# Second mixer: gate projection as seven 256-column products per panel, sums on VectorE, in four pieces over heads 3 to 7

## What was changed

Each gate panel is multiplied by the seven-product scheme over the 256 tokens. Its seven products fill four banks: C (products 1 and 2), A (5 and 6), B (3 and 7), D (4). C and A stand beside head 3, B and D beside head 4; for the second panel heads 6 and 7. Nothing stands beside heads 2, 5 and 8 any more. VectorE makes four differences of the input once (after head 1), four sums of each weight panel (after heads 2 and 5), and seven adds of each panel's products (after heads 4 and 7). ScalarE copies product 1 and takes one Silu of 128 x 1024 for each panel, in place, in head 5 and head 8, instead of four Silus of 128 x 512 straight from PSUM.

```diff
@@ -167,8 +167,9 @@
 BESIDE0 = {0: [("v", 1, 0)], 1: [("v", 1, 1)], 2: [("v", 1, 2)], 3: [("v", 1, 3)], 4: [("o", 1, 0)], 5: [("o", 1, 1)],
            6: [("o", 1, 2)]}
 BEHIND0 = [("o", 1, 3)]
-BESIDE1 = {0: [("kv", 6)], 1: [("kv", 7)], 2: [("g", 0, 2)], 4: [("g", 0, 3)], 6: [("g", 1, 2)],
-           8: [("g", 1, 3)]}
+BESIDE1 = {0: [("kv", 6)], 1: [("kv", 7)], 3: [("gs", 0, "CA")], 4: [("gs", 0, "BD")], 6: [("gs", 1, "CA")],
+           7: [("gs", 1, "BD")]}
+GATE_PRODUCTS = {"A": (5, 6), "B": (3, 7), "C": (1, 2), "D": (4,)}
 
 
 def streams_of(layer):
@@ -233,7 +234,10 @@
         if h < HEADS:
             mix1 += [("s", h, 0), ("s", h, 1)]
         for key in BESIDE1.get(h, ()):
-            mix1 += half_panel("kv", key[1]) if key[0] == "kv" else [key] + [R] * (key[2] == 3)
+            if key[0] == "kv":
+                mix1 += half_panel("kv", key[1])
+            else:
+                mix1 += [("gs", key[1], name) for name in key[2]] + [R] * (key[2] == "BD")
         if h:
             mix1 += [("o", h - 1)]
     mix1 += [("yT", m) for m in range(4)]
@@ -401,9 +405,14 @@
         n = i // 2 - 2
         return view(rv[:, 2 * s + i % 2, HALF * n:HALF * n + HALF], 2, 2, P)[:, :, h, :]
 
+    ht_ctx, ht_lat = (view(ht[:, :], KT, 2, SEQ)[:, :, s, :] for s in (CTX, LAT))
+
     def as_tile(i, a):
         return a if i < 4 else view(a, 2, P)
 
+    gs_left = {5: ht_ctx[:, 0:4, :], 6: ht_ctx[:, 4:8, :], 3: view(lnp[:, 1, :], 4, SEQ)}
+    gs_right = {m: view(S["spare"][:, HALF * i:HALF * i + HALF], 4, P) for i, m in enumerate((5, 6, 7, 4))}
+    gs_middle = [arena[:, a:a + SEQ] for a in (15104, 16128, 14848)]
     rsq = view(arena[:, 15360:15872], TT, 2, DV)
     logg, logg_t, mean = st[:, 80:96], st[:, 96:112], st[:, 128:144]
     mean_th, var_th = view(mean, TT, HEADS), view(st[:, 112:128], TT, HEADS)
@@ -418,7 +427,8 @@
              "kt_ready", "final_ready", "inv_ready", "half_ready", "tile_squares", "tile_ms", "tile_rms", "tile_inv",
              "tile_xh", "rtc_ready", "hT_sums_ready", "kv_sums_ready", "kv_first_ready", "h0_sums_ready",
              "qk_sums_ready", "qk_first_ready", "first_row_ready", "ctx_xh_ready",
-             "lat_weighted", "key_swapped")
+             "lat_weighted", "key_swapped", "gs_sums_ready", "gx_sums_ready", "gs_first_ready", "gs_raw_ready",
+             "gs_gate_ready")
     Q = {n: sem(n) for n in names}
     gb_in = sem("gb_in")
     mods_rows = S["mods_rows"]
@@ -542,7 +552,7 @@
         pool.wait_ge(pe_done, banks.full("mix1", ("hT", CTX, 3)))
         pool.dma_start(arena[:, 12288:14848], K["ret"]).then_inc(Q["ret_loaded"], 16)
         pool.dma_start(arena[:, 14848:15360], K["rope"]).then_inc(Q["ret_loaded"], 16)
-        pool.wait_ge(pe_done, banks.full("mix1", ("g", 1, 3)))
+        pool.wait_ge(pe_done, banks.full("mix1", ("gs", 1, "D")))
         pool.dma_start(gb[:, LAT, :], mods_rows[1, 0:1, 0:D].to_broadcast([P, D])).then_inc(gb_in, 16)
         pool.wait_ge(pe_done, banks.full("exp1", ("g", 1)))
         pool.dma_start(c[:, 0, :], I["final_norm_g_2"].rearrange("(a d) -> a d", a=1).to_broadcast([P, D])
@@ -654,11 +664,33 @@
                         last.then_inc(pe_done, 1)
                 last.then_inc(pe_done, 1)
 
+        def gate_products(n, names):
+
+            if names == "CA":
+                state["gs"] = panel(0, HALF)
+            w = state["gs"].rearrange("p k (u r n) -> p k u r n", u=2, r=2)
+            for name in names:
+                bank = open_bank(pe, "mix1", ("gs", n, name))
+                for j, c in enumerate(GATE_PRODUCTS[name]):
+                    if c in (5, 6, 3, 7):
+                        pe.wait_ge(Q["gs_sums_ready"], 4 * n + {5: 1, 6: 2, 3: 3, 7: 4}[c])
+                    if n == 0 and c in (5, 6, 7, 4):
+                        pe.wait_ge(Q["gx_sums_ready"], {5: 1, 6: 2, 7: 3, 4: 4}[c])
+                    for k in range(4):
+                        left = gs_left[c][:, k, :] if c in gs_left else w[:, 4 * (c in (2, 4)) + k, :, int(c in (4, 7)), :]
+                        a = P * (c == 3)
+                        right = gs_right[c][:, k, :] if c in gs_right else ht_lat[:, 4 * (c in (2, 3)) + k, a:a + P]
+                        last = mm(bank[:, SEQ * j:SEQ * j + SEQ], right, left, start=k == 0, stop=k == 3)
+                last.then_inc(pe_done, 1)
+
         def beside(stage, keys):
 
             for key in keys:
                 if key[0] == "kv":
                     key_value(key[1])
+                    continue
+                if key[0] == "gs":
+                    gate_products(key[1], key[2])
                     continue
                 if key[2] == (2 if key[0] == "g" else 0):
                     state["beside"] = panel(0, HALF)
@@ -1286,8 +1318,16 @@
         act.wait_ge(Q["ret_loaded"], 32)
         act.wait_ge(pe_done, banks.full("mix1", ("kv", 5, "D")))
 
-        def ret_gate(n, t):
-            take("mix1", ("g", n, t), rg[:, t - 2, HALF * n:HALF * n + HALF], ACT.Silu)
+        def gate_first(n):
+
+            bank, _ = full_bank(act, "mix1", ("gs", n, "C"))
+            A(gs_middle[0], bank[:, 0:SEQ], ACT.Copy).then_inc(Q["gs_first_ready"], 1)
+
+        def ret_gate(n):
+
+            act.wait_ge(Q["gs_raw_ready"], n + 1)
+            half = rg[:, :, HALF * n:HALF * n + HALF]
+            A(half, half, ACT.Silu).then_inc(Q["gs_gate_ready"], 1)
 
         for h in range(HEADS + 1):
             if h < HEADS:
@@ -1303,8 +1343,10 @@
             for key in BESIDE1.get(h, ()):
                 if key[0] == "kv":
                     first_product(key[1])
-                else:
-                    ret_gate(*key[1:])
+                elif key[2] == "CA":
+                    gate_first(key[1])
+            if h in (5, 8):
+                ret_gate(h // 8)
             if h:
                 bank, freed = full_bank(act, "mix1", ("o", h - 1))
                 A(ry[:, :, DV * (h - 1):DV * h], view(bank[:, 0:SEQ], TT, DV), ACT.Copy).then_inc(freed, 1)
@@ -1970,8 +2012,7 @@
 
             if n == 0:
                 dve.wait_ge(Q["gain_loaded"], 32)
-            for t in range(TT):
-                wait_emptied(dve, "mix1", ("g", n, 2 + t))
+            dve.wait_ge(Q["gs_gate_ready"], n + 1)
             half = slice(HALF * n, HALF * n + HALF)
             for t in range(TT):
                 ins = TTo(rg[:, t, half], rg[:, t, half], lnp[:, 0, half], ALU.mult)
@@ -1981,6 +2022,62 @@
 
             half = slice(HALF * n, HALF * n + HALF)
             TTo(ry[:, :, half], ry[:, :, half], rg[:, :, half], ALU.mult).then_inc(Q["og_ready"], 1)
+
+        def gate_sums(n):
+
+            n_panel = banks.stage_panels["mix1"][0] + 6 + n
+            dve.wait_ge(panel_in[n_panel % RING], 32 * (n_panel // RING + 1))
+            if n:
+                dve.wait_ge(pe_done, banks.full("mix1", ("gs", 0, "B")))
+            else:
+                dve.wait_ge(pe_done, banks.full("mix1", ("kv", 7, "D")))
+            w = view(ring[:, n_panel % RING, :], KT, 2, 2, P)
+            a11, a21, a12, a22 = (w[:, 4 * c:4 * c + 4, :, r, :] for c in range(2) for r in range(2))
+            s1, s2, s4 = (view4(gs_left[m]) for m in (5, 6, 3))
+            TTo(s1, a21, a22, ALU.add).then_inc(Q["gs_sums_ready"], 1)
+            dve.wait_ge(Q["gs_sums_ready"], 4 * n + 1)
+            TTo(s2, s1, a11, ALU.subtract).then_inc(Q["gs_sums_ready"], 1)
+            dve.wait_ge(Q["gs_sums_ready"], 4 * n + 2)
+            TTo(s4, a12, s2, ALU.subtract).then_inc(Q["gs_sums_ready"], 1)
+            TTo(a21, a11, a21, ALU.subtract).then_inc(Q["gs_sums_ready"], 1)
+
+        def view4(a):
+
+            return a.rearrange("p k (u n) -> p k u n", u=2)
+
+        def gate_input_sums():
+
+            dve.wait_ge(pe_done, banks.full("mix1", ("kv", 7, "D")))
+            b11, b12, b21, b22 = (ht_lat[:, 4 * r:4 * r + 4, P * c:P * c + P] for r in range(2) for c in range(2))
+            for n, (out, in0, in1) in enumerate(((gs_right[5], b12, b11), (gs_right[6], b22, gs_right[5]),
+                                                 (gs_right[7], b22, b12), (gs_right[4], gs_right[6], b21))):
+                TTo(out, in0, in1, ALU.subtract).then_inc(Q["gx_sums_ready"], 1)
+                dve.wait_ge(Q["gx_sums_ready"], n + 1)
+
+        def gate_parts(n):
+
+            dve.wait_ge(Q["gs_first_ready"], n + 1)
+            part, freed = {}, {}
+            for name in "CABD":
+                bank, freed[name] = full_bank(dve, "mix1", ("gs", n, name))
+                for j, m in enumerate(GATE_PRODUCTS[name]):
+                    part[m] = view(bank[:, SEQ * j:SEQ * j + SEQ], 2, P)
+            one, sum_16, sum_167 = (view(a, 2, P) for a in gs_middle)
+
+            def gate_tile(r, t):
+                return view(rg[:, t, HALF * n:HALF * n + HALF], 2, 2, P)[:, :, r, :]
+
+            step(TTo(sum_16, one, part[6], ALU.add))
+            step(TTo(sum_167, sum_16, part[7], ALU.add))
+            TTo(gate_tile(1, 1), sum_167, part[5], ALU.add)
```

(14 more changed lines are left out.)

## The program it belongs to

```python
def retention_mixer(h_ctx, h_lat, w_in, decay_logit, gn_g, w_out, need_ctx_out):
    n = B_HEADS * B_DK                     # 8 heads of 128
    def project(h, angles):
        p = h @ w_in                       # 256 x 1024 by 1024 x 4096
        ...
        g = p[..., 3 * n:]                 # the gate: 1024 columns
        ...
    def finish(y, g):
        ...                                # mean and variance of each head
        y = ((y - mu) * lax.rsqrt(var + EPS)).reshape(b_, t_, h_ * d_) * gn_g.astype(f32)
        y = y * jax.nn.silu(g.astype(f32))
        return y.astype(g.dtype) @ w_out
    out_ctx = finish(y_ctx, g_ctx) if need_ctx_out else None
    return out_ctx, finish(y_lat, g_lat)
```

## The kernel as it stood

| what | value |
|---|---|
| time, median of 3 runs | 2449.61 us (2446.12 to 2451.15) |
| span of the profiled execution | 2448.4 us |
| PE busy | 2302.1 us, 94% |
| VectorE (DVE) busy | 1230.4 us, 50% |
| ScalarE (ACT) busy | 402.9 us, 16% |
| bytes read from HBM | 655.12 MB |

### Its profile

One profiled execution on the slowest core, in us unless ns is written; L12 is line 12 of the kernel. 1 busy time (PEld: TensorE's weight loads), 2 busy tenths in 40 slices (PEclk: granted clock), 3 DMA queues, 4 the chain that ended last, 5 costly groups with the idle time before them and its releaser, 6 DMA issues. The chain is left out here.

```text
span 2448.4 us, 31994 instructions
## 1 busy us (share of the span) xinstructions
PE 2302.1 (94%) x13618; PEld 1477.8 (60%) x13618; DVE 1230.4 (50%) x2141; ACT 402.9 (16%) x885; POOL 38.6 (2%) x69
## 2 busy tenths in 40 slices
PE   8999999999999999999999998898899999988887
PEld 8898799499987994746644433333488543222222
DVE  7987777689877876935633221212265631111111
ACT  1221100002211010215621100000232420000001
POOL 0000000000000010000000000000000000000000
PEclk9999999999999999999999999999999999999999
DMA  9655765476557664512228999999941299999997
GB/s 325 241 166 197 229 211 213 158 258 241 172 190 247 201 227 143 212 45 52 93 110 349 421 429 427 427 427 428 404 150 35 94 359 416 428 427 428 428 428 321
DMA packets 170128, 658.43 MB, mean 269 GB/s; under 512 B 8551, under 2 KB 56163, under 8 KB 145411
## 3 DMA queue, kind: packets, MB, share of 16 engines
q1 hardware_dynamic: 164304, 639.66, 67.0%
q0 software_dynamic: 5312, 16.57, 2.2%
q10 hardware_dynamic: 370, 0.15, 0.0%
HBM read 655.12 MB, written 1.23 MB: 268 GB/s over the span
## 5 line engine op out<-in xcount | busy, mean ns | idle before, releaser
L881 PE MATMUL psum<-ring,arena 128*64 128x512 f32 (+2 forms) x2036 | 437.6, 583 | 56.1 <-DMA ring<-in_moe_w_up 35.3
L881 PEld LDWEIGHTS psum<-ring,arena 128*64 128x64 f32 (+1 forms) x2036 | 128.3, 123 | 338.8 <-issue 301.1
L912 PE MATMUL psum<-ring,lnp 128*32 128x512 f32 (+1 forms) x988 | 223.4, 598 | 35.2 <-DMA ring<-in_moe_w_down 34.9
L1806 DVE TENSOR_TENSOR lnp<-arena,psum 128x512 f32<-128x512 f32 (+2 forms) x32 | 33.8, 1056 | 411.5 <-PE psum L881 403.4
L1816 DVE TENSOR_TENSOR arena<-psum,spare 32x512 f32<-32x512 f32 x96 | 65.8, 686 | 230.3 <-PE psum L912 229.4
L2496 PE MATMUL psum<-ht,ring 128*128 128x128 f32 x1472 | 174.7, 277 | 2.5 <-DMA ring<-in_w_in 2.5
L912 PEld LDWEIGHTS psum<-ring,lnp 128*32 128x32 f32 (+1 forms) x988 | 63.7, 123 | 187.4 <-issue 149.7
L2496 PEld LDWEIGHTS psum<-ht,ring 128*128 128x128 f32 x1472 | 169.6, 193 | 6.3 <-issue 6.3
L580 PE MATMUL psum<-ring,ht 128*128 128x512 f32 x320 | 140.0, 594 | 0.0
L1227 ACT ACTIVATE lnp<-psum 128x512 f32<-128x512 f32 (+1 forms) x32 | 15.7, 490 | 625.6 <-PE psum L842 620.0
L2930 DVE SCALAR_TENSOR_TENSOR spare<-ring,arena,spare 128x512 f32<-128x512 f32 x168 | 113.8, 745 | 0.0
(11 more groups left out here) (555 smaller groups left out, 3278.1 us busy)
## 6 DMA issues: line engine op xcount, KB each, us to landing
ring<-in_moe_w_gate SPq DMA_DIRECT2D x62, 2048.0 KB
ring<-in_moe_w_up SPq DMA_DIRECT2D x61, 2048.0 KB
ring<-in_moe_w_down SPq DMA_DIRECT2D x57, 2048.0 KB
ring<-in_w_in SPq DMA_DIRECT2D x51, 1024.0 KB, 9.0
ring<-in_ada_w SPq DMA_DIRECT2D x48, 1024.0 KB
ring<-in_w_ffn_gate SPq DMA_DIRECT2D x22, 1024.0 KB
ring<-in_w_ffn_up SPq DMA_DIRECT2D x22, 1024.0 KB
ring<-in_w_ffn_down SPq DMA_DIRECT2D x20, 1024.0 KB
```

The lines of the kernel that those rows point to most:

```text
L881: last = mm(bank[w * j:w * j + w, 0:cols], (x_last if layer else x_four)[:, k, e % 4, :], row[:, cols * j:cols * j + cols], start=k == 0, ...
L912: last = mm(bank[w * j:w * j + w, :], hidT[:, e % 2, a:a + w], row[:, HALF * j:HALF * j + HALF], start=f == 0, stop=f == KT - 1)
L1806: TTo(view(hid_e[r, e % 2, 0:4 * c], 4, c), view(sil_e[r, e % 2, 0:4 * c], c, 4).rearrange("p c i -> p i c"), view(bank[r, 0:4 * c], c, 4) ...
```

## Measured

About level: a run takes 0.15% more time than it did.

The changed kernel takes 2453.54 us (median of 14 runs, 2450.74 to 2456.07), the kernel before 2449.58 us in the same session (14 runs, 2446.12 to 2453.41). The ratio is 1.0015, 95% interval 1.0008 to 1.0022: slower by about 3.7 us (the medians differ by 4.0), 0.5 us beside the predicted 2453.0. The profiled execution has a span of 2451.5 us.

A forecast was written before the change was run, and what follows sets the result against it. The prediction took the heads' loop as TensorE-bound, with VectorE becoming the limit after the change. About 3 us of later tail and perhaps 0.5 us of slower projection were summed to about +3.4 us: 2453.0 us, between 2448.5 and 2457.5.

The forecast's parts named there:

- PE spares 3.3 us.: In the heads' loop: seven products take 12.1 us a panel against 13.74 plain, 3.3 us less PE work over both panels.
- VectorE becomes the limit: In the heads' loop: 35.8 us plus 18 us of new VectorE work is 54 us, more than the loop then has.
- the weights of head 7 are done near 1940.7: On VectorE late in the loop: head 7's weights would be done near 1940.7 us instead of 1939.1.
- head 5's scores wait 1.5 us for a bank: On PE in the heads' loop: head 5's scores would wait 1.5 us.
- the forecast 18 us of new work: On VectorE: input differences 4 x 0.72, weight sums 2 x 4 x 1.23, adds 2 x about 2.7 us, together some 18 us.
- The last output ends near 1944.5.: Last head's output on PE: reuses piece C's bank, which the adds free, so ends near 1944.5 us instead of 1943.4.
- The adds in front of the scaling make the tail 3 us later.: Loop's tail: second panel's adds (2.8 us) delay scaling, gating and statistics; root and projection come about 3 us later.
- Longer idleness may slow the projection by another 0.5 us.: Start of the output projection: already slow behind 4.16 us of PE idleness; more idleness may cost another 0.5 us.
- The rival, by which VectorE's work packs better and the kernel keeps its 3.3 us: Loop's tail: adds hide behind the last output, 3.3 us kept, time 2446.3 us; no chance of its own given.

## Review

### Why the prediction was right

Main cause: the change spares TensorE (PE) 3.3 us and gives VectorE 17.3 us of sums and adds in the same stretch, which VectorE has no room for. From the first head's output to the start of the output projection VectorE is busy 57.48 of 60.57 us (before 40.22 of 57.32), and it comes late to the scaling, gating and statistics that the projection needs. So the projection starts 3.25 us later, measured from the first head's output, and the kernel takes 2453.54 against 2449.58 us. With all weight sums left out the distance is 57.68 us and the time 2450.45 us; with the adds cut to 2 of 128 columns as well it is 56.94 us and 2449.26 us. That part of VectorE's work thus costs 3.6 us of the distance.

- "PE spares 3.3 us." Right: seven products take 12.1 us a panel (3.45 us for two), the plain way 13.74. With the weight sums left out and the adds cut short, PE leaves the loop 3.3 us sooner than before.
- "VectorE becomes the limit; the weights of head 7 are done near 1940.7, head 5's scores wait 1.5 us for a bank." Right: 1940.7 and 1.48 us, and the forecast 18 us of new work were 17.3. Operation counts times durations from neighbouring rows (0.42, 0.72 and 1.23 us) were enough, because the queue had no gaps to guess. The Trainium skill (VectorE: DVE Perf Modes, "The perf-mode tier table") lists `tensor_tensor` in fp32 as 1x from SBUF and from PSUM alike. The trace agrees: 0.69 us for 512 columns and 1.23 us for 1024 are 1.05 ns a column, and so are 0.42 us for 256 columns with one operand in PSUM, with no faster mode to hope for.
- "The last output ends near 1944.5." The step that was mis-sized: it ended at 1946.6. The wait for the bank was there (2.83 us), but behind it the 16 matmuls ran at a granted clock of 0.53, the lower level of 1.2 GHz, and took 3.65 us in place of 1.95. It cost 0.2 us at most: VectorE's gate ended at 1946.92, and the statistics started at 1947.07, behind ScalarE's copy of that output (to 1947.04). With another bank for it the output came over 2 us earlier, the experts' loads 3.8 us earlier, the distance fell by those 0.2 us, and the time stayed at 2453.01 us: the loads that follow wait for work behind the projection.
- "The adds in front of the scaling make the tail 3 us later." The sum was right: the projection started at 1951.65 instead of 1948.55. The share was not the adds' alone: shortening the second panel's adds from 2.8 us to 1.1 gave 1.75 us of distance, leaving out that panel's sums 1.74 us, because after either one ScalarE's root for heads 0 to 5 ends last, which the prediction did not have. ScalarE's copy of output 6, the table load and the root in the changed kernel:

```profile
1940.18 0.38 ACT L1352 ACTIVATE c<-psum 128x256 f32<-128x256 f32 x1 [5.86 <-PE psum L1040]
1940.58 1.28 ACT L1342 ACT_TABLE_LOAD   x1
1941.87 0.21 ACT L1342 ACTIVATE st<-st 128x12 f32<-128x12 f32 x1
```

  That root needs another table than the exponentials, and the load of it takes 1.28 us in the changed kernel, from 1940.58, where the root, from 1941.87, takes 0.21 us. The Trainium skill (ScalarE: Activation LUTs, "What ACT_TABLE_LOAD costs") gives about 1283 ns, which agrees, and some 1380 ns of draining on top; here the measurement decides, since the copy ahead of the load ends 0.02 us before it and the root starts 0.01 us behind it.
- "Longer idleness may slow the projection by another 0.5 us." It did not: PE idled 6.8 us in all (2.83, 0.36 and 3.57) in place of 4.16 in the tail of the loop, but the projection's first 16 matmuls took 9.57 us against 9.62 before. What the profile leaves between the 3.25 us of a later start and the 3.7 us of the ratio lies within the ratio's interval (2.0 to 5.4 us). That the forecast time came within 0.5 us is in part luck, as this term was nothing and an unexplained remainder of its size stood in for it.
- The rival, by which VectorE's work packs better and the kernel keeps its 3.3 us (2446.3 us), did not come true, and with this dealing its price was wrong too: even with VectorE's new work almost left out the time was 2449.26 us.
- Not in the prediction: the dealing, by which PE's 3.3 us are lost even with most of VectorE's new work left out. Nothing stands beside head 8 any more, where the kernel before had 6.87 us of products that hid copy, table load, root, scaling and gate between outputs 6 and 7. With VectorE's new work almost left out but this dealing, PE idled 3.53 and 3.02 us ahead of the transposes and the projection, and the kernel took 2449.26 us, no faster than before. With the last pieces beside head 8, a free bank for the last output and its copy ahead of the Silu, the distance was 54.39 us in place of 56.94 and the time 2447.07 us; with the pieces moved alone, and the adds that free the last output's bank behind the gate, it was 56.65 us.

### What to carry to other kernels

Seven products for eight pay only where the engine that makes the sums has room: price sums and adds from rows, add them to its busy time in that stage and compare with the stage's length. Here 35.8 + 18 us stood against a loop of about 50 us, and VectorE set the end. Then look at what the matmuls were hiding: the unit before the last output covered a chain of 5.2 us on two other engines, and moving it forward gave back what seven products spared, even with VectorE's new work almost left out. A bank dealt round robin is a hidden wait too: ask who frees the one that the last unit gets.

### What the runs showed of the hardware that was not expected

Busy time by stretch in the changed kernel (the stretch, its length, PE, PEld, DVE, ACT and POOL busy with their instructions, then PE's granted clock, the DMA share and GB/s): first the last head's output, then the start of the output projection.

```profile
1942.97:1946.60 3.63, 3.63 (x16) 3.45 (x16) 3.40 (x6) 1.47 (x2) 0.00 (x0) 0.53 0.00 0
...
1951.70:1954.00 2.30, 2.30 (x3) 1.09 (x4) 1.96 (x3) 0.00 (x0) 0.00 (x0) 0.50 1.03 442
1954.00:1957.00 3.00, 3.00 (x5) 1.20 (x4) 0.00 (x0) 0.00 (x0) 0.00 (x0) 0.56 0.97 412
```

The same view of the kernel in which the last output had another bank and waited 0.64 us, at that output:

```profile
1938.90:1941.00 2.10, 2.05 (x16) 1.86 (x16) 1.92 (x6) 2.07 (x3) 0.00 (x0) 1.00 0.47 170
```

After 2.83 us of idleness the last output ran at half clock (1.2 GHz), after 0.64 us there, and after 1.53 us (second panel's adds shortened) and 2.40 us (last pieces beside head 8, adds behind the gate), at full clock (2.4 GHz). The length of the idleness alone does not decide it: in the kernel with another bank the transposes began at full clock behind 4.17 us of idleness.

```profile
1945.17:1945.60 0.43, 0.43 (x4) 0.43 (x5) 0.43 (x1) 0.00 (x0) 0.00 (x0) 1.00 1.07 457
```

The first 16 matmuls of the projection come behind 3.0 to 4.2 us of idleness and take from 8.60 to 10.17 us. In nine of the ten traces they start at half clock. In the tenth, with seven products for the first panel alone, they started at full clock, and it fell to half about a microsecond later, while PE was busy without a gap:

```profile
1947.66:1948.30 0.64, 0.64 (x2) 0.40 (x3) 0.61 (x2) 0.00 (x0) 0.00 (x0) 1.00 0.96 410
1948.30:1949.00 0.70, 0.70 (x3) 0.25 (x2) 0.67 (x2) 0.00 (x0) 0.00 (x0) 0.88 1.04 445
1949.00:1950.00 1.00, 1.00 (x2) 0.33 (x1) 0.76 (x1) 0.00 (x0) 0.00 (x0) 0.50 1.08 459
```

With the same 4.16 us of idleness the 16 matmuls took 9.62 us (kernel before), 8.80 (first panel alone) and 10.17 (last pieces beside head 8). What decides between them these runs don't show. So up to about 1.5 us of a single execution is the clock's, not the edit's, which is why the traces are better read by the start of the projection than by its end.
